# Where the third and fourth hidden chunk of a feed-forward are turned: in its input stage or in its output stage

## The edit

Of the 11 hidden chunks only 0 and 1 are now turned in the input stage, and chunks 2 to 10 in the first column chunk of the output stage. There the nine turns come after the splits of units 0, 2, 5, 8, 10, 13, 15, 17 and 19 (before: seven turns, after units 0, 3, 6, 9, 12, 15 and 18), and the nine fetches ahead of the loads of units 0, 5, 7, 10, 13, 15, 18, 20 and 21 (before: 0, 5, 8, 11, 14, 17 and 20). The halves of a chunk are written one unit after its turn. Chunks 2 and 3 keep their places in the buffers. TensorE waits for a late chunk at the unit that first needs it, now from chunk 2 on.

```diff
-LATE_CHUNKS = range(DC, FJ)
-LATE_TURN_AT = [3 * i for i in range(FJ - DC)]
-LATE_FETCH_AT = [0] + [at + 5 for at in LATE_TURN_AT[:-1]]
+HERE = 2
+LATE_CHUNKS = range(HERE, FJ)
+LATE_TURN_AT = [0, 2, 5, 8, 10, 13, 15, 17, 19]
+LATE_FETCH_AT = [0] + [at + 5 for at in LATE_TURN_AT[:6]] + [20, 21]
...
-                for turned_here, pairs in ((True, (1, DC + 1)), (False, (DC + 1, FJ))):
+                for turned_here, pairs in ((True, (1, HERE + 1)), (False, (HERE + 1, FJ))):
...
-                with eng.Fori(1, DC + 1) as j:
+                with eng.Fori(1, HERE + 1) as j:
                     pair(j, first_hi[:, bass.ds(4 * j - 4, 4), :])
-                with eng.Fori(DC + 1, FJ) as j:
+                with eng.Fori(HERE + 1, FJ) as j:
                     pair(j, None)
 
             def ffn_out(base, hid, name, x_hi_of, h_hi, gain):
+                def late_dst(c):
+                    return x_hi_of[:, 4 * c:4 * c + 4] if c < DC else hid_hi[:, 4 * c - KT:4 * c - KT + 4]
+
                 for u in range(U22):
                     split(base, 0, u, U22)
                     if u - 1 in LATE_TURN_AT:
                         c = LATE_CHUNKS[LATE_TURN_AT.index(u - 1)]
-                        fill_hi(turned, number(TURNS, hid, c) + 1, hid_hi[:, 4 * c - KT:4 * c - KT + 4])
+                        fill_hi(turned, number(TURNS, hid, c) + 1, late_dst(c))
...
-                with eng.Fori(1, DC + 1) as j:
+                with eng.Fori(1, HERE + 1) as j:
                     pair(j, first_hi[:, bass.ds(4 * j - 4, 4), :], first_lo[:, bass.ds(4 * j - 4, 4), :])
-                with eng.Fori(DC + 1, FJ) as j:
+                with eng.Fori(HERE + 1, FJ) as j:
                     pair(j, None, None)
...
-                        fill_lo(split_number(hid, c), hid_lo[:, 4 * c - KT:4 * c - KT + 4],
-                                hid_hi[:, 4 * c - KT:4 * c - KT + 4])
+                        k_hi_to, k_lo_to = (a_hi, a_lo) if hi is None else (b_hi, b_lo)
+                        at = 4 * c
+                        if c >= DC:
+                            k_hi_to, k_lo_to, at = hid_hi, hid_lo, 4 * c - KT
+                        fill_lo(split_number(hid, c), k_lo_to[:, at:at + 4], k_hi_to[:, at:at + 4])
...
                     if u == 0 or UK * u % 4 == 0 and UK * u // 4 in LATE_CHUNKS:
-                        eng.wait_ge(t_read, number(FILLS, hid, UK * u // 4 if u else DC - 1) + 1)
+                        eng.wait_ge(t_read, number(FILLS, hid, UK * u // 4 if u else HERE - 1) + 1)
```

## What the kernel has to compute

```python
def swiglu(x, w_in, w_out):
    gate, up = jnp.split(x @ w_in, 2, axis=-1)
    return (jax.nn.silu(gate) * up) @ w_out

h = x
h = h + 0.5 * swiglu(rmsnorm(h, ffn1_norm), ffn1_w_in, ffn1_w_out)
...                       # token mixing and cross-attention
h = h + 0.5 * swiglu(rmsnorm(h, ffn2_norm), ffn2_w_in, ffn2_w_out)
return rmsnorm(h, final_norm)
```

## Baseline

| | |
|---|---|
| time, median of three | 2108.42 us |
| the profiled execution: time, span | 2111.37 us, 2109.4 us |
| granted TensorE clock | 0.999 |
| busy: TensorE / VectorE / ScalarE | 2092.7 / 1646.2 / 1127.6 us |
| VectorE's split of one weight unit (L1312), 765 times | 1224 ns each |
| chain that ended last, by engine | PE 75%, DVE 11%, DMA 6%, issue 5%, ACT 2% |
| share of DMA queue 1 in 16 engines' span | 69.2% |

### Profiler output for the unedited kernel

How to read it: one execution, slowest core, us unless ns; L and a number is a source line. 1 busy time by engine, 2 the same in 40 slices (tenths; PEclk the granted TensorE clock), 3 DMA queues, 4 the chain that set the end, 5 groups by cost and what they waited for, 6 DMA issues and landing times.

```text
span 2109.4 us, 26451 instructions
## 1 busy us (share of the span) xinstructions
PE 2092.7 (99%) x9357; PEld 1729.9 (82%) x9357; DVE 1646.2 (78%) x1843; ACT 1127.6 (53%) x1301; POOL 38.3 (2%) x50
## 2 busy tenths in 40 slices
PE   9999999999999999999999999999999999999998
PEld 7878888888878888888888888888887888888887
DVE  7999998886878676566655656569999999877796
ACT  7555555554545565456544555455555555545454
POOL 0000000000000030000000000000000000000000
PEclk9999999999999999999999999999999999999999
DMA  8676666688666877876588776676667666697565
GB/s 294 220 234 225 214 214 213 220 248 268 200 221 224 272 246 215 243 211 190 174 283 245 231 212 185 195 246 218 211 219 223 223 202 207 222 324 211 188 211 160
DMA packets 185328, 472.50 MB, mean 224 GB/s; under 512 B 17056, under 2 KB 67616, under 8 KB 185120
## 3 DMA queue, kind: packets, MB, share of 16 engines
q1 hardware_dynamic: 183088, 464.11, 69.2%
q0 software_dynamic: 1728, 6.82, 1.0%
q10 hardware_dynamic: 432, 0.53, 0.1%
HBM read 443.60 MB, written 27.79 MB: 223 GB/s over the span
## 4 chain that ended last, share of the span: by engine, by line
PE 75%; DVE 11%; DMA 6%; issue 5%; ACT 2%; DVEq 0%; SPq 0%; ACTq 0%; POOLq 0%; POOL 0%
PE acc L2109 15%; PE acc L2111 15%; PE acc L2112 15%; PE acc L2133 6%; PE acc L2134 6%; PE acc L2132 6%; DMA raw<-in_ffn_w_in 5%; DVE w_lo L1312 5%; PE acc L2215 2%; PE acc L2217 2%; PE acc L2216 2%; DMA raw<-in_ffn_w_out 1%; DVE t_raw L1441 1%; ACT w_hi L809 1%; DVE raw L1437 1%
## 5 line engine op out<-in xcount | busy, mean ns | idle before, releaser
L809 ACT ACTIVATE w_hi<-raw 128x1024 fp32r<-128x1024 f32 x765 | 797.0, 1056 | 758.6 <-PE acc L2112 353.4
L1312 DVE TENSOR_TENSOR w_lo<-raw,w_hi 128x1024 fp32r<-128x1024 f32 x765 | 925.1, 1224 | 320.7 <-ACT w_hi L809 316.3
L2109 PE MATMUL acc<-w_hi,a_hi 128*128 128x512 f32 x680 | 265.0, 390 | 0.0
L2111 PE MATMUL acc<-w_lo,a_hi 128*128 128x512 f32 x680 | 264.6, 389 | 0.0
L2112 PE MATMUL acc<-w_hi,a_lo 128*128 128x512 f32 x680 | 264.6, 389 | 0.0
L2109 PE MATMUL acc<-w_hi,b_hi 128*128 128x512 f32 x512 | 200.4, 391 | 0.0
L2111 PE MATMUL acc<-w_lo,b_hi 128*128 128x512 f32 x512 | 199.3, 389 | 0.0
L2112 PE MATMUL acc<-w_hi,b_lo 128*128 128x512 f32 x512 | 199.3, 389 | 0.0
L2132 PE MATMUL acc<-w_hi,a_hi 128*128 128x512 f32 x460 | 179.0, 389 | 0.0
L2132 PE MATMUL acc<-w_hi,b_hi 128*128 128x512 f32 x460 | 178.9, 389 | 0.0
L2133 PE MATMUL acc<-w_lo,a_hi 128*128 128x512 f32 x460 | 178.9, 389 | 0.0
(11 more groups left out here) (359 smaller groups left out, 3204.2 us busy)
## 6 DMA issues: line engine op xcount, KB each, us to landing
raw<-in_ffn_w_in SPq DMA_DIRECT2D x349, 512.0 KB, 4.3
raw<-in_ffn_w_out SPq DMA_DIRECT2D x176, 512.0 KB, 4.5
raw<-in_w_mix_in SPq DMA_DIRECT2D x80, 512.0 KB, 4.4
raw<-in_w_ckv SPq DMA_DIRECT2D x64, 512.0 KB, 4.3
memq<-bounce SPq DMA_DIRECT2D x196, 128.0 KB, 4.2
bounce<-stage SPq DMA_DIRECT2D x37, 512.0 KB, 5.9
raw<-in_w_mix_out SPq DMA_DIRECT2D x32, 512.0 KB, 4.5
raw<-in_w_cq SPq DMA_DIRECT2D x32, 512.0 KB, 4.2
```

The costliest lines, as they stand in the source:

```text
L809: eng.activation(w_hi[:, u % RING], raw[:, u % RING], ACT.Copy).then_inc(w_hi_done, 1)
L1312: eng.tensor_tensor(w_lo[:, u % RING], raw[:, u % RING], w_hi[:, u % RING].bitcast(f32), ALU.subtract).then_inc(w_lo_done, 1)
L2109: eng.matmul(dst, x_hi[:, rows], w_hi[:, slot, i], start=start and i == 0, stop=False)
L2111: eng.matmul(dst, x_hi[:, rows], w_lo[:, slot, i], start=False, stop=False)
```

## Expected

The prediction took TensorE to set the time nearly everywhere. From 2108.4 us it subtracted 3.6 gained in the input stages and added 5.0 lost in the output stages: 2110.0 us, range 2104.8 to 2117.0.

## Timing with the edit

New time over old: 1.0019, so close to no change.

The kernel after takes 2114.41 us (median of 11 executions, 2110.86 to 2116.75), the kernel before in the same comparison 2110.46 us (2106.48 to 2112.88). The ratio is 1.0019, 95% interval 1.0010 to 1.0028: the change costs about 4 us, between 2.1 and 5.9. The profiled execution of after has a span of 2113.8 us against 2109.4.

A forecast was written before the change was run, and what follows sets the result against it.

The forecast's parts named there:

- The gain, forecast 3.6 us: Input stages, iterations 3 and 4: removing two turns saves 1.20 and 2.36 us in the two feed-forwards, 3.56 us counted in full.
- No slack to be had in the output stage: Output stage, first column chunk: TensorE is busy all 59.8 us, nothing waits yet, and one fetch buffer would pace the turns.
- The step that missed: Output stage, first column chunk: turns 6.5 us apart make the last chunk's split 2.5 us late per feed-forward, 5 us lost.
- the 0.2%: Whole kernel: outcome class of a time within 0.2% of the kernel before, chance 0.50.
- "slower": Whole kernel: outcome class of the change making it slower, chance 0.36.
- The way in which it could have come out faster: Output stage: loads thin to two per turn, fetches under 5 us, no unit waits, leaving 2104.9 us; faster had chance 0.14.

## Looking back

### Why the prediction was right in its mechanism and too low in its loss

**Main cause.** The change costs about 4 us (ratio 1.0019, 1.0010 to 1.0028; 2114.41 us against 2110.46) because it takes some 3.6 us out of the input stages and puts some 7.0 us into the first column chunk of the output stages. With the two turns left out altogether the kernel took 2106.24 us against 2109.50; with the input stage unchanged and only the output stage turning nine chunks it took 2117.33 us against 2109.85. Most of the 7.0 us is made by the one fetch buffer: a fetch can go only when the turn before it has read the buffer, and its data come several us later. Turns therefore start 7.18 us apart in the mean (482.62 to 525.71 us, six steps, first feed-forward), while TensorE, at 2.72 us a unit, wants a new hidden chunk every 5.44 us. It waits for chunks at units 16 and 18 in the first feed-forward and at unit 16 in the second. With every other fetch going to a second buffer, the two column chunks were 2.2 us longer than before in the profiled execution, and not 7.0.

**The gain, forecast 3.6 us: right.** It was read from iterations 3 and 4 of the input stages, which took 84.16 and 85.32 us against 82.96 us for a pair without turns, and counted in full. After the change both take 82.96 us, and the run without the two turns was 3.6 us faster (1.7 to 5.5). That the size fits so well is in part luck. The kernel with only the output stage changed and the kernel before with a second buffer also turn four chunks in the input stage, and in their profiled executions iterations 3 and 4 took 84.13 and 83.92, and 84.04 and 84.48 us: 2.1 and 2.6 us above 82.96 in the two feed-forwards together, not 3.6. One thing was not foreseen: the waits in the first two iterations, which keep their turn, differ between executions. In the profiled execution after, they added 3.6 us in the first feed-forward and 1.0 us in the second, where before they had added 1.8 and 2.0 us; over all seven kernels profiled they added 2.0 to 4.8 us in the two together, with four turns or two. A gain of this kind can't be read from one trace of after; why these waits differ stays open.

**No slack to be had in the output stage: right.** The prediction said that TensorE had no wait in that chunk, that the buffer and not TensorE would pace the turns, and that the last chunks would come late. Trace and runs bear this out but for one point: the prediction counted the lateness at unit 20, for the last chunk, while TensorE waited at units 16 and 18 and the last chunk came in time. With a second buffer the time came back to 2109.05 us against 2109.85, while the same buffer in the kernel before changed nothing (2110.62 against 2109.50).

**The step that missed is the size of the loss.** The prediction counted six steps of an assumed 6.5 us from the third turn to the last, added the split, and compared the end with the moment at which TensorE wants the last chunk: 2.5 us late in each feed-forward, 5 in all. It came out as 7.0 us (4.4 to 9.7, so the times alone do not rule out 5). Turns stood 7.18 us apart in the first feed-forward, and its chunk grew by 5.2 us; in the second they stood 6.69 us apart (1881.59 to 1921.74), and it grew by 1.8 us. Six steps make 0.1 us of spacing worth 0.6 us at the end, so a mean taken between two steps, of 6.1 and 7.8 us, was too coarse. These were also among the shorter ones. In the two output stages of the kernel before, nine steps ended with VectorE waiting for the fetch; they took 6.1 to 10.1 us, 8.6 in the mean. Two of the longer ones, 473.64 to 483.60 and 1887.61 to 1897.70, begin and end at these lines of VectorE's timeline before:

```profile
473.64 1.26 DVE L1352 STREAM_TRANSPOSE tp<-memq 128x1024 f32<-128x1024 f32 x1 [0.34 <-DMA memq<-bounce]
...
483.60 1.26 DVE L1352 STREAM_TRANSPOSE tp<-memq 128x1024 f32<-128x1024 f32 x1 [3.50 <-DMA memq<-bounce]
...
1887.61 1.26 DVE L1352 STREAM_TRANSPOSE tp<-memq 128x1024 f32<-128x1024 f32 x1 [0.34 <-DMA memq<-bounce]
...
1897.70 1.26 DVE L1352 STREAM_TRANSPOSE tp<-memq 128x1024 f32<-128x1024 f32 x1 [3.79 <-DMA memq<-bounce]
```

A second error hid part of the first. The prediction let the third turn start 14.0 us after the column chunk begins, as before; after the change it started 12.4 and 11.8 us after it. With the measured starts and spacings the same sum makes the last chunk 4.7 and 1.2 us late, 5.9 us in all, near the 7.0 us measured. With the measured spacings alone it would have said almost 10.

The forecast of 2110.0 us lies 4.4 us below the measured 2114.41. Of that, 2.0 us is the kernel before, which took 2110.46 us in the comparison and 2108.42 us when the forecast was made; the rest is the change, forecast at +1.4 us and measured at about +4. The ratio of 1.0019 lies just inside the 0.2% to which the prediction gave a chance of 0.50, and its interval reaches to 1.0028, into the "slower" to which it gave 0.36.

The spacing is made up of the turn (1.26 us), the issue of the fetch's four transfers (1.81 us) and the wait for them to land. That they wait among the loads is a guess from the DMA share of 0.88; no run varies the loads alone. The transfers, of 128 KB, took from 2.3 to 6.7 us from issue to landing, with a median of 3.3. That is the last line of the view of the buffer's tile, kernel after, first output stage:

```profile
DMA to landing us min/median/max: 2.3/3.3/6.7
```

The Trainium skill, page "DMA: Bandwidth & Descriptors", section "Anatomy of one DMA — SWDGE (gpsimd) path", gives about 2.0 us fixed plus the bytes at 436 GB/s for a transfer on the software path; for 128 KB that is an estimate of 2.3 us. The fastest of these came to the same 2.3 us, though on a hardware queue, for which the fit was not made; the median is 1 us and the slowest 4.4 us above it.

**The way in which it could have come out faster** was that the loads thin out at two per turn, the fetches land within 5 us and no unit waits. The loads did thin out, but the steps between the last turns were still 7.87, 7.71 and 5.28 us: only the last was fast enough.

**What stays open.** With two buffers some 2 us of the loss remain in the two chunks (77.15 and 77.18 us against 76.07). The trace has one wait in each: 0.79 us for a split weight unit in the first feed-forward, behind a load that took 10.85 us to land, and 0.75 us for a late chunk in the second. The DMA share there is 1.01 and 0.98, against 0.88 and 0.90 with one buffer, so the DMA engines look like the next limit; no run tests that.

### What to carry to other kernels

Before work is moved from a stage that waits into one that doesn't, compare the longest dependent loop there, not the busy shares: here VectorE was idle for 19 of the 60 us of the chunk that took the work (40.55 us busy in 59.80), and still TensorE waited, because fetch, turn and the next fetch through one buffer took 7.2 us (6.7 in the second feed-forward) and the consumer wanted one every 5.4 us. Take the time of such a loop from all its turns in the trace, not from two of them. The Trainium skill, page "Trainium Kernel Development and Optimization", section "Best Practices", says to double-buffer so that DMA overlaps with compute; this case agrees as far as 2109.05 us with two buffers against 2114.41 us with one, and shows that it gives nothing (2110.62 against 2109.50) where the loop is no limit. Move work and its buffers together, and look at the DMA share again: here the second buffer raised it from 0.88 to 1.01, and some 2 us of the loss stayed.

### What the runs showed of the hardware that was not expected

The time from issue to landing of equal 128 KB transfers spread from 2.3 to 6.7 us within one stretch of 55 us, at a DMA share of 0.85 to 0.88. With two fetch buffers, and a DMA share of 1.01 instead of 0.88, their median over the first column chunk was 6.1 us for one buffer and 6.5 us for the other, against 3.5 us with one buffer, and that of the 512 KB loads 7.3 us against 5.6. And SyncE's queue, when it waits for a semaphore ahead of a fetch, holds all loads behind it: one such wait in each feed-forward, of 8.7 and 9.0 us, cost the run that left the two turns out and raised their counters late all of its gain (2114.02 us, against 2106.24 us with the counters raised early).
